# Branch products split in high and low parts, three attention units in flight, and the probabilities scaled on ScalarE

## The diff under test

`unit_tile` takes a third tile for the probabilities in turn, so the scores, the maxima and the exponentials of unit u+1 are issued ahead of the transposes of unit u-1; the first unit's scores are issued ahead of a wait for the compressed branch's transposes. The multiplication by the reciprocal sums goes from VectorE (`shares`) to ScalarE (`scaled`); VectorE makes the reciprocals only. The branch weights are loaded in halves and split in high parts (ScalarE) and low parts (GpSimd, for `pc` VectorE); the attention outputs are split by GpSimd; every branch product is made of three products in the rounded type. The low parts of the gate quarters that VectorE made (`gate_low`) go to GpSimd. The gated products are written to PSUM first, and `pa`, `pb` and `pc` are summed from there. The diff, cut to its core (left out: names of semaphores, their counts, and the reordering of the branch weights in memory):

```diff
@@ -151,6 +151,10 @@
          (("pb", 0, 0), ("pb", 0, 1)), (("pb", 1, 0), ("pb", 1, 1)), (12, 13, 14, 15)]
 HIGH2 = {0: (0, 1), 1: (2, 3), 4: (4, 5), 5: (6, 7), 8: (8, 9), 9: (10, 11)}
 BRANCH2 = {"pa": (0, 0, 2), "pb": (1, 2, 3), "pc": (2, 5, 3)}
+BHIGH2 = {2: ("pa", 0), 3: ("pa", 1), 6: ("pb", 0), 7: ("pb", 1), 9: ("pc", 0)}
+BRAW = 2048
+YORDER = (0, 1, 2, 4, 3, 5, 6, 7)
+YDONE = (1, 2, 3, 5, 6, 7, 8, 9)
 HALVES = ((0, 0, P), (P, P, T))
 DIL_SLOPE = [2.0 ** (-8.0 * (2 * h + 1) / 12) for h in range(DILH)]
 NSA_SLOPE = [2.0 ** (-8.0 * (2 * h + 2) / 12) for h in range(NSAH)]
@@ -382,6 +387,17 @@
         fold = part("fold", after("hidp"), 32)
         merged2 = part("merged2", place["fmT"][0], NT, D)
+        pair_at = cst[:, CONST0:CONST0 + 2 * SPAN].rearrange("p (g n) -> p g n", g=2)
+
+        def unit_tile(u):
+
+            n = (u + 1) % 3
+            return pair_at if n == 2 else att[:, n, 0:len(UNITS2[u][1]), :]
+
+        def unit_small(u):
+
+            return small[:, 96 + 16 * (u % 3):112 + 16 * (u % 3)]
+
         ckw = big[:, place["g2"][0]:place["g2"][0] + 4096].rearrange("p (c n) -> p c n", c=16)
         cvw = [big[:, place["g2"][0] + 4096:after("g2")].rearrange("p (c n) -> p c n", c=8),
                aflat[:, 0:2048].rearrange("p (c n) -> p c n", c=8)]
@@ -400,6 +416,10 @@
         wh2 = nc.alloc_sbuf_tensor_at("wh2", [P, 4, 1024], F32R, offset=dring_at)
         wl = nc.alloc_sbuf_tensor_at("wl", [P, 2, SLOT], F32R, offset=ring_at)
         third = nc.alloc_sbuf_tensor_at("third", [P, SLOT], F32R, offset=dring_at)
+
+        yTh = nc.alloc_sbuf_tensor_at("yTh", [P, 8, T], F32R, offset=finalb_at)
+        yTl = nc.alloc_sbuf_tensor_at("yTl", [P, 8, T], F32R, offset=hn_at)
+        bh2 = nc.alloc_sbuf_tensor_at("bh2", [P, 2, 3 * 512], F32R, offset=tenth_at)
         ft = hflat.rearrange("p (a n) -> p a n", a=4)
@@ -595,6 +609,21 @@
             eng.wait_ge(s_rq[slot][q], 16 * (before + 1))
+        def branch_half(br, half, kind):
+
+            size = BRANCH2[br][2] * 512
+            if kind == "high":
+                return bh2[:, half, 0:size]
+            return (wl if kind == "low" else ring)[:, NL[br] % 2, BRAW * half:BRAW * half + size]
+
+        def branch_landed(eng, br, half):
+
+            eng.wait_ge(s_bw[half], 16 * (BRANCH2[br][0] + 1))
+
+        def branch_count(br, half):
+
+            return 2 * BRANCH2[br][0] + half + 1
+
         GM = 2
         HM = 4
         BANK = {name: n % 4 for n, (name, _) in enumerate(GROUPS)}
@@ -803,8 +827,22 @@
                     sp.dma_start(dst, wb[:, at:at + n].rearrange("p (c n) -> p c n", n=CH)).then_inc(s_cw[i], 16)
                     at += n
+            def branch_weights(br):
+
+                at, size = offs[br]
+                for half in range(2):
+                    if br == "pa":
+                        quarter_used(sp, LI["h2"], 2 * half + 1)
+                    else:
+                        grouped(sp, f"{'pa' if br == 'pb' else 'pb'}{2 * half + 1}")
+                    sp.dma_start(branch_half(br, half, "raw"), wb[:, at + half * size // 2:at + (half + 1) * size // 2]
+                                 ).then_inc(s_bw[half], 16)
+
             for name, _, _ in LOADS2:
                 n = NL[name]
+                if name in BRANCH2:
+                    branch_weights(name)
+                    continue
                 load_into(name, wb, n - n0 >= 2 and n - 2)
                 if name == "dilq":
                     sp.wait_ge(s_sca, NALL + 3)
@@ -1767,9 +1805,16 @@
                     at = (h % 2) * T + t * P
                     mm = pe.transpose(ps[0:NC, 5 + h // 2, at:at + P], pcm[:, t * NSAH + h, :], ident)
             mm.then_inc(s_cpt, 1)
-            pe.wait_ge(s_cpc, 3)
             pe.wait_ge(s_fsc, 1)
             emptied(pe, GI["h3"])
+
+            def unit_scores(u, between):
+
+                kind, heads = UNITS2[u]
+                scores_two(AT2[u], kind, heads[0])
+                if kind == "dil":
+                    beside_shares(between.pop(0))
+                    scores_one(AT2[u] + 2, heads[2])
             def scores_one(s, h):
@@ -1853,9 +1898,15 @@
             def branch(br, half, t, out):
-                i, c0, nk = BRANCH2[br]
-                landed(pe, br)
-                return token(out, t, wtile(br), 512 * half, 512 * (half + 1), yT2[:, c0:c0 + nk, :], nk)
+                _, c0, nk = BRANCH2[br]
+                pe.wait_ge(s_partl, 2 + branch_count(br, half))
+                w = [branch_half(br, half, kind).rearrange("p (c n) -> p c n", c=nk) for kind in ("high", "low")]
+                for c in range(nk):
+                    pe.wait_ge(s_ya, AH + YORDER.index(c0 + c) + 1)
+                    for k, (i, j) in enumerate(((0, 0), (0, 1), (1, 0))):
+                        mm = pe.matmul(out, (yTh, yTl)[i][:, c0 + c, t * P:(t + 1) * P], w[j][:, c, :],
+                                       start=(c, k) == (0, 0), stop=(c, k) == (nk - 1, 2))
+                return mm
             def beside_shares(item):
@@ -1863,22 +1914,19 @@
                     split_quarter(LH + 2 + item // 4, item % 4)
                     return
                 br, half, t = item
-                pe.wait_ge(s_y, AH + {"pa": 2, "pb": 6}[br])
                 group_start(f"{br}{2 * half + t}")
                 branch(br, half, t, bank(f"{br}{2 * half + t}")).then_inc(s_grp, 1)
             o = AH
+            unit_scores(0, [])
+            pe.wait_ge(s_cpc, 3)
             for u in range(len(UNITS2) + 1):
                 todo = list(FILL2[u])
-                if u < len(UNITS2):
-                    kind, heads = UNITS2[u]
-                    if kind == "dil":
-                        scores_two(AT2[u], kind, heads[0])
-                        beside_shares(todo.pop(0))
-                        scores_one(AT2[u] + 2, heads[2])
-                    else:
-                        scores_two(AT2[u], kind, heads[0])
-                if len(todo) == 2 or u in (0, len(UNITS2)):
+                if u == 0:
+                    beside_shares(todo.pop(0))
+                if u + 1 < len(UNITS2):
+                    unit_scores(u + 1, todo)
+                if len(todo) > 1:
                     beside_shares(todo.pop(0))
                 if u >= 1:
                     turn_shares(u - 1)
@@ -2421,28 +2469,51 @@
             def exponentials(u):
                 kind, heads = UNITS2[u]
-                sm = small[:, 96 + 16 * (u % 2):112 + 16 * (u % 2)]
+                sm = unit_small(u)
                 for t, (lo, hi) in enumerate(((0, P), (P, SPAN))):
-                    act.wait_ge(s_nm, AH + 2 * u + t + 1)
+                    act.wait_ge(s_nm, AH + 3 * u + t + 1)
                     if kind == "dil":
-                        a = att[:, (AH + u) % 2, :, lo:hi]
+                        a = unit_tile(u)[:, :, lo:hi]
                         ins = nc.scalar.activation(a, a, ACT.Exp, bias=sm[:, t:t + 1], accum_out=sm[:, 4 + t:5 + t])
                     else:
                         for g in range(2):
-                            a, n = att[:, (AH + u) % 2, g, lo:hi], 2 * t + g
+                            a, n = unit_tile(u)[:, g, lo:hi], 2 * t + g
                             ins = nc.scalar.activation(a, a, ACT.Exp, bias=sm[:, n:n + 1],
                                                        accum_out=sm[:, 4 + n:5 + n])
                 ins.then_inc(s_exp, 1)
+            def scaled(u):
+
+                kind, heads = UNITS2[u]
+                r = unit_small(u)[:, 8:12]
+                act.wait_ge(s_nm, AH + 3 * u + 3)
+                for t, (lo, hi) in enumerate(((0, P), (P, SPAN))):
+                    if kind == "dil":
+                        a = unit_tile(u)[:, :, lo:hi]
+                        ins = nc.scalar.activation(a, a, ACT.Copy, scale=r[:, t:t + 1])
+                    else:
+                        for g in range(2):
+                            a = unit_tile(u)[:, g, lo:hi]
+                            ins = nc.scalar.activation(a, a, ACT.Copy, scale=r[:, 2 * t + g:2 * t + g + 1])
+                ins.then_inc(s_p, 1)
+
+            def branch_high(br, half):
+
+                branch_landed(act, br, half)
+                nc.scalar.activation(branch_half(br, half, "high"), branch_half(br, half, "raw"), ACT.Copy
+                                     ).then_inc(s_parth, 1)
+
             o = AH
+            exponentials(0)
             for u in range(len(UNITS2) + 1):
-                late = u >= 1 and u < len(UNITS2) and UNITS2[u][0] != "dil"
-                if u >= 1 and not late:
+                if u >= 1:
                     shares_out(u - 1)
                 if u < len(UNITS2):
-                    exponentials(u)
-                if late:
-                    shares_out(u - 1)
+                    scaled(u)
+                if u + 1 < len(UNITS2):
+                    exponentials(u + 1)
+                if u == len(UNITS2):
+                    branch_high("pc", 1)
```

(134 more changed lines are left out.)

## The computation

```python
# second block; x (1, 256, 1024)
h = rms_norm_2(x, norm1_g)
proj = h @ w_in + b_in                      # queries, keys, values, gate logits
y_a = fox_attention(...)                    # 4 heads of 64
y_b = dilated_attention(...)                # 6 heads of 64, in 3 groups
y_c = nsa_attention(...)                    # 6 heads of 64: compressed, selected, window
g = jax.nn.sigmoid(gates).reshape(B_, S, 3, D)
merged = (g[:, :, 0] * (y_a @ w_pa)         # 256 x 1024
          + g[:, :, 1] * (y_b @ w_pb)       # 384 x 1024
          + g[:, :, 2] * (y_c @ w_pc))      # 384 x 1024
x = x + merged @ w_o
x = x + conv_ffn(rms_norm_2(x, norm2_g), w_up, conv_w, conv_b, w_down)
return rms_norm_2(x, final_g)

def masked_softmax(s, mask):
    s = jnp.where(mask, s, NEG_INF)
    m = jnp.max(s, axis=-1, keepdims=True)
    e = jnp.where(mask, jnp.exp(s - m), 0.0)
    l = jnp.maximum(jnp.sum(e, axis=-1, keepdims=True), TINY)
    return e / l, (m + jnp.log(l))[..., 0]
```

## Where the time went without the edit

| | |
|---|---|
| median of 3 runs | 987.58 us |
| the profiled execution's own time | 989.9 us |
| its span in the trace | 988.1 us |
| TensorE matmuls busy, of the span | 945.2 us, 96% |
| VectorE, ScalarE, GpSimd busy | 502.4, 384.7, 381.3 us |
| share of the chain that ended last: TensorE, DMA, VectorE, ScalarE | 80%, 9%, 5%, 3% |
| 640 to 770 us: TensorE, VectorE, ScalarE, GpSimd busy of 130 us | 123.67, 80.65, 59.32, 20.23 us |
| 700 to 710 us: TensorE, VectorE, ScalarE, GpSimd busy of 10 us | 8.98, 8.16, 6.68, 0.00 us |

### Profiler output for the unedited kernel

How to read it: one execution, slowest core, us unless ns; L and a number is a source line. 1 busy time by engine, 2 the same in 40 slices (tenths; PEclk the granted TensorE clock), 3 DMA queues, 4 the chain that set the end, 5 groups by cost and what they waited for, 6 DMA issues and landing times.

```text
span 988.1 us, 15162 instructions
## 1 busy us (share of the span) xinstructions
PE 945.2 (96%) x6071; PEld 700.5 (71%) x6071; DVE 502.4 (51%) x883; ACT 384.7 (39%) x616; POOL 381.3 (39%) x249
## 2 busy tenths in 40 slices
PE   8999999999999998989898999999999999999997
PEld 4886688777887453533343899776556799999996
DVE  3374175555166532222223613547766288777775
ACT  3453265545334321211112545444552354343342
POOL 3675667454863255243410888830004400000000
PEclk9999999999999999999999999999999999999999
DMA  9998964433999999999999778524323566363611
GB/s 370 413 396 326 356 197 143 128 95 101 337 341 369 354 416 412 409 412 412 413 413 361 298 280 262 148 65 128 107 81 112 190 257 256 133 249 127 241 56 42
DMA packets 50698, 252.08 MB, mean 255 GB/s; under 512 B 10704, under 2 KB 11344, under 8 KB 33744
## 3 DMA queue, kind: packets, MB, share of 16 engines
q1 hardware_dynamic: 44160, 248.10, 66.3%
q0 software_dynamic: 6480, 3.17, 1.1%
HBM read 294.22 MB, written 1.05 MB: 299 GB/s over the span
## 4 chain that ended last, share of the span: by engine, by line
PE 80%; DMA 9%; DVE 5%; ACT 3%; issue 2%; SPq 0%; POOL 0%; DVEq 0%; POOLq 0%; ACTq 0%
PE ps L1017 34%; PE ps L1396 17%; DMA big<-in_pieces_dram 6%; PE ps L1528 3%; PE ps L859 2%; PE ps L1606 2%; PE ps L1557 2%; PE ps L949 2%; PE ps L1138 2%; DMA cst<-in_pieces_dram 2%; DMA big<-in_mod_dram 2%; PE ps L1485 1%; PE ps L1543 1%; PE ps L1621 1%; PE ps L1042 1%
## 5 line engine op out<-in xcount | busy, mean ns | idle before, releaser
L2508 POOL TENSOR_TENSOR wl<-ring,wh 128x1024 fp32r<-128x1024 f32 (+5 forms) x128 | 279.9, 2206 | 216.0 <-ACT wh L1968 210.1
L1968 ACT ACTIVATE wh<-ring 128x1024 fp32r<-128x1024 f32 (+5 forms) x144 | 139.4, 981 | 125.7 <-PE ps L1017 88.7
L1017 PE MATMUL ps<-wh,hTh 128*128 128x512 f32 (+3 forms) x380 | 151.9, 400 | 2.6 <-DVE wl L3448 1.5
L1017 PE MATMUL ps<-wl,hTh 128*128 128x512 f32 (+3 forms) x380 | 146.5, 385 | 0.0
L1017 PE MATMUL ps<-wh,hTl 128*128 128x512 f32 (+3 forms) x348 | 134.3, 386 | 0.0
L1396 PE MATMUL ps<-hTs,wsp 128*128 128x256 f32 x1056 | 128.7, 284 | 0.6 <-DVE wsp L3264 0.6
L1396 PEld LDWEIGHTS ps<-hTs,wsp 128*128 128x128 f32 x1056 | 128.1, 192 | 1.5 <-DVE wsp L3264 0.8
L2500 POOL TENSOR_TENSOR small<-small 128x2 f32<-128x2 f32 (+2 forms) x7 | 5.3, 759 | 259.9 <-DVE small L3597 192.7
L1017 PEld LDWEIGHTS ps<-wh,hTh 128*128 128x128 f32 x380 | 71.9, 189 | 27.0 <-issue 11.2
L1017 PEld LDWEIGHTS ps<-wl,hTh 128*128 128x128 f32 x380 | 72.1, 190 | 12.6
L1017 PEld LDWEIGHTS ps<-wh,hTl 128*128 128x128 f32 x348 | 65.8, 189 | 13.2
(11 more groups left out here) (545 smaller groups left out, 1718.4 us busy)
## 6 DMA issues: line engine op xcount, KB each, us to landing
big<-in_pieces_dram SPq DMA_DIRECT2D x34, 2048.0 KB, 20.2
ring<-in_wa_dram SPq DMA_DIRECT2D x64, 512.0 KB, 4.4
big<-in_mod_dram SPq DMA_DIRECT2D x11, 2048.0 KB, 11.5
ring<-in_ffn_dram SPq DMA_DIRECT2D x11, 2048.0 KB, 8.8
ring<-in_wb_dram SPq DMA_DIRECT2D x40, 512.0 KB, 4.1
dring<-in_ffn_dram SPq DMA_DIRECT2D x11, 1024.0 KB, 4.9
tenth<-in_pieces_dram SPq DMA_DIRECT2D x8, 1024.0 KB, 16.0
ring<-in_wb_dram SPq DMA_DIRECT2D x12, 384.0 KB, 5.4
```

The source lines that it names most:

```text
L1017: mm = pe.matmul(out, x[i], y[j], start=(p, c, k) == (0, 0, 0), stop=(c, k) == (KD - 1, 2), skip_group_check=True)
L1968: nc.scalar.activation(quarter(name, q, "high"), quarter(name, q, "raw"), ACT.Copy).then_inc(s_qh, 1)
L2508: nc.gpsimd.tensor_tensor(quarter(name, q, "low"), quarter(name, q, "raw"), quarter(name, q, "high"), ALU.subtract).then_inc(s_ql, 1)
```

## A guess before measuring

The prediction took TensorE to bound the kernel where the change acts and in the feed-forward stage behind it. Its terms, 5.5 + 1.5 + 3 - 2 = 8 us less, gave 979.5 us, range 974.0 to 986.0 us.

## Measured

Change in run time: -1.2%.

The changed kernel takes 976.0 us (median of 6 runs, 974.41 to 976.84) against 986.24 us for the kernel before (median of 6 runs, 984.79 to 989.19): a ratio of 0.9884, 95% interval 0.987 to 0.9899. That is 10.2 us less.

What follows compares the result with a forecast made beforehand.

Steps and rivals of the forecast that it cites:

- Cheaper products, 5.5 us: Branch products: three rounded products cost 0.69 us against 0.86 us plain, 0.17 us less for each of 32, 5.5 us in all.
- The wait ahead of the first scores, 1.5 us: TensorE's wait for ScalarE's three copies of the compressed branch, about 1.5 us, would be filled by the early first scores.
- The third unit and GpSimd's low parts, 3 us, less 2 us for ScalarE: Attention loop: one more unit in flight and GpSimd's low parts remove about 3 us of TensorE's waits; ScalarE takes back 2.
- ScalarE's overload, 2 us: In units with branch products, ScalarE has 8 to 9 us of work against TensorE's 5 or 6; 2 us are lost.
- 25 us of added work on ScalarE: ScalarE takes on scaling and rounding of branch weights, some 25 us on top of 59.32 us.
- Low parts on GpSimd and scaling on ScalarE: VectorE loses multiplications and most subtractions; low parts on GpSimd, with one more unit in flight, remove about 3 us of waits.
- The rival, a ScalarE that bounds most units and ends at 991 us: ScalarE's in-order queue makes TensorE wait about 1 us more in each of eleven units; chance 0.07 for slower by over 0.5%.

## Looking back

### Why the prediction was right in its total, and which term of it was off

The forecast was 979.5 us, 974 to 986, from a sum of 8 us: 5.5 us for cheaper branch products, 1.5 us for the wait ahead of the first scores, 3 us for waits that a third unit in flight and GpSimd's low parts would remove, less 2 us for an overloaded ScalarE. Measured were 976.0 us against 986.24 us, ratio 0.9884 (0.987 to 0.9899): 10.2 us less. In the two profiles the stretch from the compressed branch's scores to the last pc product falls from 123.08 to 111.06 us, 12.0 us, and what follows takes 223.1 and 223.2 us, so nothing is lost behind it.

**The main cause is two things of like size: TensorE's work in the branch products got cheaper, and its waits got shorter, where a third unit in flight keeps the cheaper products from opening new ones.** In the stretch TensorE's busy time falls from 116.75 to 109.62 us and its idle time from 6.33 to 1.44 us. Of the busy time 5.5 us are the products (worked out from 32 products at 0.17 us; with plain products put back alone TensorE was busy for 5.2 us more) and 1.4 us are a lower granted clock behind the wait ahead of the first scores. Of the idle time 1.6 us are that wait and 3.3 us other waits in the attention loop. These four make 11.8 of the 12.0 us.

The runs show how the parts depend on each other. Starting from the kernel before, the split products and the early first scores alone take 980.48 us and bring the stretch from 123.08 to 117.41 us; the third unit, with the scaling on ScalarE, brings 976.12 us and 112.75 us; moving the low parts of the gate weights to GpSimd brings 111.06 us, and nothing that the medians show. Taken out of the changed kernel alone, a part is worth something else: with two units in flight the kernel took 982.7 us and the stretch grew by 7.6 us to 118.64 us (TensorE idle for 6.6 us, 4.8 us of it waiting for ScalarE's scaling), with plain 32-bit products it took 980.93 us and the stretch grew by 4.25 us to 115.31 us.

- *Cheaper products, 5.5 us:* right. Three chunks took 2.59 us before and 2.08 us after. About 1 us of the saving is spent again on TensorE's idle time beside the pa products (0.48 us of idle time with plain products, 1.44 us with split ones, of 120 us), which leaves 4.25 us.
- *The wait ahead of the first scores, 1.5 us:* right for the wait (1.62 us of idle time), but it left out the clock. With the first scores put back behind that wait, the profiled run's stretch grew by 4.88 us; with the wait filled by products of zeros it grew by 1.69 us. The difference, 3.2 us, is a granted clock at 0.5 for 6 to 7 us behind the idle time. By the times and mean clocks it does not come in every run: of four runs without the filling, two took 979.37 and 980.76 us, at mean clocks of 0.990 and 0.988, and two took 976.0 us, at 0.996. In the profile of the kernel before, the clock cost 1.4 us (two quarters of the gate weights in 7.29 us instead of 5.91).
- *The third unit and GpSimd's low parts, 3 us, less 2 us for ScalarE:* the term that was too small. The prediction had 1 us net; TensorE's idle time outside the wait ahead of the first scores fell from 4.7 to 1.4 us, 3.3 us net. This miss and the clock's 1.4 us point the same way, so no two errors cancelled in the total. What the term took for granted was that the rest of the change leaves the waits of the kernel before as they are. It does not: with the split products and the early first scores alone, two units in flight, TensorE was idle for 6.05 us, all of it behind the first scores, and lost another 1.7 us to the clock (111.36 us busy against 109.62). From there the other parts bring 6.35 us. Whether the new waits come from the shorter products, which hide less of the chain of maxima, exponentials and scaling, or from the rounding that splitting adds to ScalarE, no run separates.
- *ScalarE's overload, 2 us:* the place was right and the size nearly. TensorE is idle for 1.44 us beside the pa products, where ScalarE is busy for 9.93 of 10 us; with the scaling back on VectorE it is idle for 0.54 us. The 25 us of added work on ScalarE were right as well: 83.22 us of 130 us, from 59.32.
- *Low parts on GpSimd and scaling on ScalarE:* neither is a gain by itself that the medians show. With the scaling back on VectorE the kernel took 974.2 us and the stretch was 0.9 us shorter; with the low parts of the gate weights back on VectorE it took 976.12 us and the stretch was 1.7 us longer, of which 1.5 us are new idle time of TensorE. With two units in flight and the scaling on VectorE, GpSimd's low parts even cost 2.7 us (120.15 us against 117.41 us for the stretch), because VectorE's multiplications waited beside them and TensorE for these, 3.7 us: a product of 4 columns took 1.74 us, and two that took 0.43 and 0.68 us before took 5.22 us. With the third unit the stretch is not longer for that move.
- *The rival, a ScalarE that bounds most units and ends at 991 us:* it did not come about. ScalarE is busy for 83.22 of 130 us, and has its time full only beside branch products (9.93 of 10 us beside pa, where TensorE waits, and 10.00 of 10 us beside pb, where it does not).

What stays open: what the third unit would be worth on the kernel before, with plain products, was not tried. It is 7.6 us beside the other parts of the change and 117.41 - 112.75 = 4.7 us (together with the scaling on ScalarE) with the low parts of the gate weights on VectorE. What decides whether the clock falls behind a short wait stays open too.

### What to carry to other kernels

When matmuls in a software pipeline are made cheaper, price the waits anew: the same chain of maxima, exponentials and reciprocals may then have less TensorE work to hide behind, and one more unit in flight may be worth more than the idle time that the old profile shows. A short TensorE wait may cost two to three times its length where the clock falls behind it (1.62 us of waiting and 1.4 us of clock here, 1.7 and 3.2 us in another run), or its length alone; independent work issued ahead of the wait removes both costs. Where GpSimd takes work from VectorE, look at what VectorE still does with two inputs in SBUF beside it, and see that enough units are in flight to hide it.

### What the runs showed of the hardware

- A TensorE wait of 1.6 us was followed by a granted clock at the lower of its two levels (0.5, 1.2 GHz) for 3 to 4 us in the kernel before, and one of 1.7 us by 6 to 7 us of it in the changed kernel with its first scores put back behind the wait; with eight products of zeros in that wait the clock stayed at 1.0. The length of the wait did not decide it: in the kernel before with the split products and the early first scores alone, the clock fell behind a wait of 1.17 us and stayed at 1.0 behind waits of 1.65 and 1.68 us. The 1.44 us of idle time in the changed kernel, at most 0.96 us at a time, had no such effect.
- Beside GpSimd's subtractions some of VectorE's operations with two inputs in SBUF took longer, and others did not: of the 128x512 multiplications in SBUF five took 1,675 ns on average and three 681 ns in the changed kernel with its scaling put back on VectorE, where all eight took 684 ns in the kernel before, while the mask's addition with one input in PSUM took 550 ns before and after, and the maxima 676 ns. This agrees with what the Trainium skill states, "SBUF — State Buffer", section "Who interferes with whom": an instruction of VectorE with two inputs in SBUF contends with a GpSimd instruction that reads SBUF, the ports that they share are an exclusive lock, and reductions do not contend on this chip. With two units in flight and the scaling on VectorE, a product of 4 columns, which took 0.17 us in the kernel before, started at 696.68 us and ended at 698.42 us, where GpSimd's second subtraction of four ended by an even division of its 9.55 us (698.48 us): as if it had waited for the rest of that one instruction.
- One 128x512 product in plain 32-bit floats costs TensorE 0.86 us, and in the rounded type 0.23 us, so three rounded products (0.69 us) are cheaper than one plain one: 2.08 against 2.59 us over three chunks.
